# First attention of a fused two-layer block: scores as stacked fp32r products, and a ring of three weight buffers

**Profile.** How to read it: one execution, slowest core, us unless ns; L and a number is a source line. 1 busy time by engine, 2 the same in 40 slices (tenths; PEclk the granted TensorE clock), 3 DMA queues, 4 the chain that set the end, 5 groups by cost and what they waited for, 6 DMA issues and landing times.

```text
span 450.3 us, 7284 instructions; the slowest of 8 cores (448.2 to 450.3 us)
## 1 busy us (share of the span) xinstructions
PE 441.6 (98%) x2790; PEld 382.2 (85%) x2790; DVE 263.2 (58%) x447; ACT 252.2 (56%) x441; POOL 248.3 (55%) x140
## 2 busy tenths in 40 slices
PE   8899999999999999999999999999999999999997
PEld 7688887877788878877898999999999999876765
DVE  2797454336456466656646354497663345985572
ACT  3782673634424545779525566425444477877970
POOL 0005023303223404657935487986998868999874
PEclk9899999999999999999999999999999999999999
DMA  7980445133014032311842766656565668799611
GB/s 164 279 269 3 142 156 172 47 117 119 1 47 119 23 89 62 92 49 48 201 148 78 197 180 188 188 186 186 188 186 177 187 177 271 189 282 273 190 47 47
DMA packets 33481, 64.87 MB, mean 144 GB/s; under 512 B 3084, under 2 KB 22188, under 8 KB 33448
## 3 DMA queue, kind: packets, MB, share of 16 engines
q1 hardware_dynamic: 32904, 64.16, 49.1%
q10 hardware_dynamic: 544, 0.26, 0.2%
HBM read 61.79 MB, written 0.52 MB: 138 GB/s over the span
## 4 chain that ended last, share of the span: by engine, by line
PE 86%; POOL 5%; DVE 2%; ACT 2%; DMA 2%; issue 1%; SPq 0%; DVEq 0%
PE ps L1867 16%; PE ps L1868 15%; PE ps L1869 15%; PE ps L2251 9%; POOL weights_a L585 3%; PE ps L1895 3%; PE ps L2110 3%; PE ps L2084 3%; PE ps L1925 3%; PE ps L1911 3%; DMA xin<-in_x 2%; PE ps L2363 2%; PE ps L2444 2%; PE ps L2365 2%; PE ps L2364 2%; POOL weights_c L585 1%
## 5 line engine op out<-in xcount | busy, mean ns | idle before, releaser
L513 POOL TENSOR_TENSOR weights_a<-weights_in_a,weights_a 128x1024 fp32r<-128x1024 f32 x46 | 109.7, 2404 | 109.9 <-ACT weights_a L662 109.6
L1868 PE MATMUL ps<-xl,weights_a 128*128 128x258 f32 (+3 forms) x376 | 111.5, 297 | 0.0
L1868 PEld LDWEIGHTS ps<-xl,weights_a 128*128 128x128 f32 x376 | 71.1, 189 | 1.5
L1867 PE MATMUL ps<-xh,weights_a 128*128 128x258 f32 (+3 forms) x216 | 68.5, 317 | 0.0
L1869 PE MATMUL ps<-xh,weights_a 128*128 128x258 f32 (+3 forms) x216 | 66.3, 307 | 0.0
L662 ACT ACTIVATE weights_a<-weights_in_a 128x1024 fp32r<-128x1024 f32 x46 | 48.1, 1055 | 22.7 <-DMA weights_in_a<-in_w 22.7
L1226 DVE TENSOR_TENSOR split_a<-ps,split_a 128x512 fp32r<-128x512 f32 (+1 forms) x32 | 20.9, 654 | 55.2 <-ACT split_a L684 55.2
L1867 PE MATMUL ps<-xl,weights_a 128*128 128x258 f32 (+1 forms) x176 | 49.8, 283 | 0.0
L1869 PE MATMUL ps<-xl,weights_a 128*128 128x258 f32 (+1 forms) x176 | 49.5, 281 | 0.0
L1867 PEld LDWEIGHTS ps<-xh,weights_a 128*128 128x128 f32 x216 | 40.7, 188 | 7.1 <-issue 5.6
L1869 PEld LDWEIGHTS ps<-xh,weights_a 128*128 128x128 f32 x216 | 40.7, 188 | 2.1
(11 more groups left out here) (332 smaller groups left out, 1089.2 us busy)
## 6 DMA issues: line engine op xcount, KB each, us to landing
weights_in_a<-in_w SPq DMA_DIRECT2D x68, 512.0 KB, 3.8
weights_in_b<-in_w SPq DMA_DIRECT2D x22, 512.0 KB, 4.4
weights_in_c<-in_w SPq DMA_DIRECT2D x8, 512.0 KB, 6.7
xin<-in_x SPq DMA_DIRECT2D x5, 512.0 KB, 14.4
vback<-vtok SPq DMA_DIRECT2D x4, 448.0 KB, 3.5
xin<-in_x SPq DMA_DIRECT2D x3, 384.0 KB, 10.8
weights_in_a<-in_w SPq DMA_DIRECT2D x3, 384.0 KB, 11.9
xs<-in_x SPq DMA_DIRECT2D x1, 1032.0 KB, 12.0
```

Source lines behind the costliest of these rows:

```text
L513: pool.tensor_tensor(wlo[s][:, :, :], wraw[s][:, :, :], whf[s][:, :, :], ALU.subtract).then_inc(sig(f"w_lo{s}"), 1)
L1867: pe.matmul(dst, whi[s][:, k, :], a, start=(n == 0), stop=False)
L1868: pe.matmul(dst, whi[s][:, k, :], z, start=False, stop=False)
```

**Timings so far.**

- time, median of 3 runs: 452.75 us (452.23 to 473.55)
- the profiled execution: 452.09 us, span 450.3 us on its slowest core
- TensorE (PE) busy: 441.6 us, 98%
- VectorE, ScalarE, GpSimd busy: 263.2, 252.2, 248.3 us
- chain that ended last: PE 86%, POOL 5%
- score products (L1895): 64 instructions, from 72.4 to 221.1 us
- high part of a weight block (ScalarE, L662): 1,055 ns each, 46 of them
- low part of a weight block (GpSimd, L513): 2,404 ns each, 46 of them

**Reference program.**

```python
def stick_breaking_attention(q, k, v):           # first block, 8 heads of 64, 1,024 tokens
    for i in range(S // Q_BLOCK):                # query blocks of 128; a core owns one block
        z = einsum('bqhd,bkhd->bhqk', qb, kb) * scale
        mask = s_idx[None, :] < t_idx[:, None]
        log_1m_beta = where(mask, log_sigmoid(-z), 0.0)
        cum = cumsum(log_1m_beta, axis=-1)
        a = where(mask, exp(log_sigmoid(z) + cum[..., -1:] - cum), 0.0)
        outs.append(einsum('bhqk,bkhd->bqhd', a, vb))

def first_block(...):
    h = rmsnorm(x, norm_g)                       # 1,024 wide
    pool_v, pool_gate, sb_q, sb_k, sb_v, sb_gate, mem_q, mem_gate = split(h @ w_in)
    y_pool = pool_mixer(pool_v, ...) * silu(pool_gate)
    y_sb = stick_breaking_attention(sb_q, sb_k, sb_v) * silu(sb_gate)
    y_mem = memory_attention(mem_q, ...) * silu(mem_gate)
    return x + concat(y_pool, y_sb, y_mem) @ w_out

# second block: a short-convolution mixer, then sliding-window attention, unchanged here
```

**Change tried.** For pairs 1 to 3 the keys and queries are split into a high half (fp32r, ScalarE) and a low half (GpSimd). A head's keys are laid out as 128 rows, the high half on the head's own 64 rows and the low half on the other 64. Its queries come as two tiles: the high half on both row groups, and the low half on its own rows with zeros on the others. Two fp32r products of 128 rows a head then add the three terms high·high, high·low and low·high. Pair 0 keeps the fp32 products. The key tiles of pairs 1 and 3 take the place of the fourth weight buffer (`at(..., 88, ...)`), so the ring of this stage has three; `kraw` has two used slots. The high and low parts of several weight blocks are made at other places of the order; small loads (rope rows, gains) are moved, and output block `B_OUT1 + 1`, which has the fourth buffer, is loaded after the last scores.

```diff
+STAGE_SLOTS = 3
+RAW_SLOT = (0, 1, 1, 0)
...
-        return STAGE1.index(b) % EARLY
+        return STAGE1.index(b) % STAGE_SLOTS
...
+        pair_keys = {1: at("keys_13", 88, [2, S], F32R), 2: at("keys_2", 195, [2, S], F32R)}
+        pair_keys[3] = pair_keys[1]
+        pair_queries = {1: (at("queries_1_hi", 190.875, [2, BAND], F32R)[:, :, :], at("queries_1_lo", 188.8125, [2, BAND], F32R)[:, :, :]),
+                        2: (at("queries_hi", 147, [2, BAND], F32R)[:, :, :], at("queries_lo", 149, [2, BAND], F32R)[:, :, :]),
+                        3: tuple(xh[:, n, 0:2 * BAND].rearrange("p (h t) -> p h t", h=2) for n in range(2))}
...
             weights(B_OUT1 + 4)
-            weights(B_OUT1 + 1)
             weights(B_OUT1 + 2)
             weights(B_OUT1 + 3)
+            sy.wait_ge(sig("z_ready"), UNITS)
+            weights(B_OUT1 + 1)
...
+            def keys_lo(p):
+                if p == 1:
+                    pool.wait_ge(sig("msq_used"), KC)
+                else:
+                    b = B_MQ[1] if p == 2 else B_SG[0]
+                    pool.wait_ge(sig(f"w_lo{SLOT[b]}"), HALVES_TURN[b])
+                for h in range(2):
+                    own, other = rows_of(h), rows_of(1 - h)
+                    pool.wait_ge(sig("pair_hi"), 3 * p - 2 + h)
+                    pool.tensor_tensor(pair_keys[p][other, h, :], kraw[RAW_SLOT[p]][own, :],
+                                       pair_keys[p].bitcast(F32)[own, h, :], ALU.subtract).then_inc(sig("pair_lo"), 1)
+                    pool.wait_ge(sig("pair_lo"), 3 * p - 2 + h)
+
+            def queries_lo(p):
+                hi, lo = pair_queries[p]
+                ...
+                pool.wait_ge(sig("pair_hi"), 3 * p)
+                for h in range(2):
+                    own, other = rows_of(h), rows_of(1 - h)
+                    link(pool.tensor_scalar(lo[other, h, :], qraw[p % 3][other, CONV_HALO:], 0.0, None, ALU.mult))
+                    link(pool.tensor_tensor(lo[own, h, :], qraw[p % 3][own, CONV_HALO:], hi.bitcast(F32)[own, h, :], ALU.subtract))
+                pool.sem_inc(sig("pair_lo"), 1)
...
+            def keys_hi(p):
+                emptied(sc, f"k{p}0")
+                emptied(sc, f"k{p}1")
+                if p == 2:
+                    block_used(sc, B_MEM + 3)
+                for h in range(2):
+                    own = rows_of(h)
+                    sc.activation(pair_keys[p][own, h, :], kraw[RAW_SLOT[p]][own, :], ACT.Copy).then_inc(sig("pair_hi"), 1)
+
+            def queries_hi(p):
+                ...
+                for h in range(2):
+                    for rows in (0, 1):
+                        ins = sc.activation(pair_queries[p][0][rows_of(rows), h, :], qraw[p % 3][rows_of(h), CONV_HALO:], ACT.Copy)
+                ins.then_inc(sig("pair_hi"), 1)
...
+                if (u, at) == (1, 1):
+                    keys_hi(1)
+                if (u, at) == (1, 2):
+                    queries_hi(1)
...
+                if (u, at) == (5, 2):
+                    keys_hi(2)
+                if (u, at) == (6, 0):
+                    queries_hi(2)
...
+                if (u, at) == (8, 2):
+                    keys_hi(3)
+                    copy_hi(B_SG[1])
                 if (u, at) == (9, 0):
...
+                    queries_hi(3)
...
-                    copy_hi(B_MG[0])
                 if (u, at) == (11, 0):
                     halo_hi()
+                    copy_hi(B_MG[0])
...
                 if (u, at) == (13, 0):
                     memory_exp(2)
+                if (u, at) == (13, 2):
                     copy_hi(B_PG[0])
-                if (u, at) == (13, 2):
...
-                if u % 4 == 0:
-                    for use in (f"k{p}0", f"k{p}1", f"q{p}"):
+                if u and u % 4 == 0:
+                    pe.wait_ge(sig("pair_lo"), 3 * p)
+                if u == 0:
+                    for use in ("k00", "k01", "q0"):
...
                 for h in range(2):
-                    own = rows_of(h)
-                    ins = pe.matmul(ps[:, Z_BANK + h, c0:], qraw[p % 3][own, own_queries(u)],
-                                    kraw[p % 3][own, first:first + HALF - c0], start=True, stop=half == 1,
-                                    skip_group_check=True)
+                    own, z, at_keys = rows_of(h), ps[:, Z_BANK + h, c0:], slice(first, first + HALF - c0)
+                    if p == 0:
+                        ins = pe.matmul(z, qraw[0][own, own_queries(u)], kraw[0][own, at_keys], start=True, stop=half == 1,
+                                        skip_group_check=True)
+                        continue
+
+                    queries = slice(own_queries(u).start - CONV_HALO, own_queries(u).stop - CONV_HALO)
+                    for n in range(2):
+                        ins = pe.matmul(z, pair_queries[p][n][:, h, queries], pair_keys[p][:, h, at_keys], start=(n == 0),
+                                        stop=(n == 1 and half == 1), skip_group_check=True)
```

More of the change, by code:

```diff
@@ L248, in build @@
         h_y, h_sel = at("h_y", 186.5, [PAIRS, 2], F32), at("h_sel", 186.5625, [16], F32)
-        h_low, h_all = at("h_low", 147, [2 * PAIRS, 64], F32), at("h_all", 149, [2 * PAIRS, 64], F32)
+        h_low, h_all = at("h_low", 139, [2 * PAIRS, 64], F32), at("h_all", 141, [2 * PAIRS, 64], F32)
         ybuf = at("ybuf", 186.75, [KC, W], F32)
@@ L286, in build @@
         qsq, qrot = at("qsq", E0 + 7, [KC, 64], F32), at("qrot", E0 + 13, [KC, 16], F32)
-        rope_rows, gains = at("rope_rows", 195, [2, OWN], F32), at("gains", 196, [64], F32)
+        rope_rows, gains = at("rope_rows", 205, [2, OWN], F32), at("gains", 206, [64], F32)
         h2, h3 = (xh[:, :, 0:BAND], xh[:, :, BAND:2 * BAND]), (xl[:, :, 0:OWN], xl[:, :, OWN:2 * OWN])
@@ L292, in build @@
         ktab = cst[:, C_ZERO:C_ZERO + P]
-        turns, qgain = cst[:, C_PERM:C_PERM + 6 * ROT].rearrange("p (b w) -> p b w", b=3), at("qgain", 197, [64], F32)
+        turns, qgain = cst[:, C_PERM:C_PERM + 6 * ROT].rearrange("p (b w) -> p b w", b=3), at("qgain", 206.25, [64], F32)
         qnorm, rown = at("qnorm", D0 + 9.5, [3 * KC], F32), at("rown", D0 + 9.75, [2, 2], F32)
@@ L471, in _ @@
                 weights(b)
-            block_used(sy, B_MEM + 3)
-            sy.dma_start(rope_rows[0:ROT, :, :], rope[0:ROT, :, 0:OWN]).then_inc(sig("rope_in"), 16)
             for b in STAGE1[10:17]:
                 weights(b)
+            ready(sy, "mtok")
+            sy.dma_start(rope_rows[0:ROT, :, :], rope[0:ROT, :, 0:OWN]).then_inc(sig("rope_in"), 16)
             sy.wait_ge(sig("pw_zero"), 1)
@@ L486, in _ @@
             sy.wait_ge(sig("const_in"), 16)
-            sy.dma_start(ktab[:, 0:2 * ROT], ropeq).then_inc(sig("ktab_in"), 16)
-            sy.dma_start(qgain[:, :], gainq).then_inc(sig("gain_in"), 16)
+            sy.dma_start(ktab[:, 0:2 * ROT], ropeq).then_inc(sig("turns_in"), 16)
+            sy.dma_start(qgain[:, :], gainq).then_inc(sig("turns_in"), 16)
             weights(B_OUT1)
             weights(B_OUT1 + 4)
-            weights(B_OUT1 + 1)
             weights(B_OUT1 + 2)
             weights(B_OUT1 + 3)
+            sy.wait_ge(sig("z_ready"), UNITS)
+            weights(B_OUT1 + 1)
             for b in range(B_OUT1 + 5, SPLIT):
@@ L524, in memory_square @@
                 ins.then_inc(sig("msq_used"), 1)
+            def keys_lo(p):
[12 more added lines that the diff above has]
+                hi, lo = pair_queries[p]
+                if p > 1:
+                    b = B_K[3] if p == 2 else B_SG[1]
+                    pool.wait_ge(sig(f"w_lo{SLOT[b]}"), HALVES_TURN[b])
+                pool.wait_ge(sig("pair_hi"), 3 * p)
[4 more added lines that the diff above has]
+                pool.sem_inc(sig("pair_lo"), 1)
             def gate(n):
@@ L589, in _ @@
                 pool.memset(hq[n][:, :], 0.0).then_inc(sig("hq_zero"), 1)
-            pool.memset(vback[0][0:1, 0, :], 0.0).then_inc(sig("v_first"), 1)
+            pool.memset(vback[0][0:1, 0, :], 0.0).then_inc(sig("hq_zero"), 1)
             weight_lo(B_K[0])
@@ L601, in _ @@
                         memory_square(k)
+                if u == 1:
+                    keys_lo(1)
+                    queries_lo(1)
                 if u == 2:
                     weight_lo(B_K[2])
+                if u == 3:
                     weight_lo(B_Q[2])
-                if u == 3:
                     weight_lo(B_MQ[0])
-                if u == 4:
+                if u == 5:
                     weight_lo(B_MQ[1])
-                if u == 5:
+                    keys_lo(2)
                     weight_lo(B_K[3])
                 if u == 6:
+                    queries_lo(2)
                     weight_lo(B_Q[3])
                     weight_lo(B_SG[0])
-                if u == 7:
+                if u == 8:
+                    keys_lo(3)
                     weight_lo(B_SG[1])
                 if u == 9:
+                    queries_lo(3)
                     block_used(pool, B_K[3])
```

(58 more changed lines are left out.)

**Forecast.** TensorE was taken to bound the kernel in the first attention. From 452.75 us, 1.6 saved by the scores and 0.7 added for TensorE idling gave about 451.8 us, range 449.8 to 455.0.

**Outcome.** The kernel now needs 1.9% more time.

The changed kernel takes 461.88 us (median of 6 runs, 458.73 to 480.98) against 452.62 us before (6 runs). The ratio is 1.019, interval 1.015 to 1.023: slower by about 9 us (1.9% of 452.62 is 8.6). The profiled execution took 462.22 us, with a span of 460.4 us on its slowest core. The highest times of both kernels are disturbed runs; medians, here and in the experiments, include such runs and ratios leave them out, so gains are compared by the ratios.

A forecast was written before the change was run, and what follows sets the result against it.

The forecast's parts named there:

- TensorE bounds the attention: First attention, 200 to 225 us: TensorE busy 24.38 of 25.00 us, so other work is hidden only if TensorE never waits.
- The scores save 1.6 us: Scores of 12 of 16 units: nine save about 0.14 us each, three with 384 columns about 0.11 each.
- ScalarE and GpSimd have room for the splits: Splits of keys and queries: about 8 us a pair on GpSimd, thrice, with room to 180 us, none added after 200.
- The ring of three costs 0.7 us: Attention: blocks refill later, ScalarE, in order, holds the softmax while waiting for a landing; TensorE idles 0.7 us.
- no stage after the attention changes: Behind the first attention: no stage changes, so no term was added there.
- those that the forecast named: Weight blocks PG1, SG3 and PG0 in the attention, said to follow closer on their predecessor in the ring.
- The refill of 7.3 us: A ring block's landing 3.8 us, high part about 1.1 and low part 2.40, said to fit a unit of about 9 us.
- The route to a slower kernel: Attention: ScalarE stands at two or three late blocks, 2 us each, attention stalls, 457 us; slower by over 2%: chance 0.02.

**Why the prediction was wrong.**

The forecast was 451.8 us, a gain of 0.9 us, from 1.6 us that the new scores save and 0.7 us of waits for weight blocks. The kernel took 461.88 us against 452.62, by the ratio 8.6 us more. The main cause is two waits of TensorE that the new buffers and the new work of ScalarE set up, each followed on the slowest core by a stretch at its lower clock. With both mended the kernel took 453.56 us, ratio 1.0018 to the kernel before. The saving of the new scores was real and larger than forecast.

**TensorE bounds the attention: right.** It was full before, so each new wait lengthens the kernel. Nearly all of the loss lies between the first scores and the fourth output block; what follows took 197.54 us against 197.05.

**The scores save 1.6 us: right in kind, too small.** The forecast compared four fp32 instructions (1.06 us) with four fp32r products 0.23 us apart. It left out the edges: from the transposes ahead of the scores to the second product behind them, the time fell from 1.93 us (159.34 to 161.27) to 1.60 us (162.96 to 164.56). So a unit saves 0.33 us, not 0.14, at most 4.0 us over twelve units. With both stalls mended, core 5 had an attention stage of 165.21 us against 165.80 before, though its waits there came to 3.5 us in place of 1.0. Thus the products gave back about 165.80 + 2.5 - 165.21 = 3.1 us, an estimate.

**ScalarE and GpSimd have room for the splits: a step that failed.** The forecast priced GpSimd's share (8 us a pair; measured 4.85 us for two key halves and 3.0 for the queries) but gave ScalarE's share no price: 2.1 us for a pair's keys and 1.70 for its queries. And it counted room over the stage, not what stands behind each item in ScalarE's order. In the seventh unit of the attention the split of the third pair's queries (four copies, 1.70 us) and a weight copy (1.06 us) ran ahead of the copy of the transposed block that TensorE needed next. TensorE idled 1.43 and 0.78 us, and the granted clock of that stretch of 10 us fell to 0.85: seven instructions started 0.43 us apart, in place of 0.23. Moving the query split behind that copy, and nothing else, brought the kernel from 461.88 to 455.84 us (by the ratios a gain of 4.5 us), with TensorE at clock 1.00 in the same stretch.

**What a wait costs.** In the changed kernel all eight cores ran at the lower clock after the stall of 1.43 and 0.78 us. With only the output blocks' buffers mended the stall was the same, but five cores fell to the lower clock after it and three stayed at 1.00. Two cores with equal waits, one with the fall and one without, took 168.00 and 166.82 us for the attention, so the fall cost about 1.2 us on top. The Trainium skill, "TensorE: Matmul & The Clock Gate", section "What's actually happening", says that "the default state is throttled, and activity releases the throttle"; these traces agree in that the falls came after idle time, and add that the same idle time did not bring one on every core. The section "Wait — 56ns, not 53.3ns?" gives 426.7 ns between starts at 512 columns for the lower clock and 215.7 ns for the full one; the traces have 0.43 us, which agrees, and 0.23 us, a little more.

**The ring of three costs 0.7 us, and no stage after the attention changes: the step that failed most.** The forecast looked at the refill of blocks inside the attention alone. There its mechanism is real, and larger than 0.7 us: on the slowest core TensorE idled 0.77 us in the sixth unit and 1.04 us in the fifteenth because ScalarE stood at a block that had not landed. The second of these blocks, the last of the ring, is among those that the forecast named; it landed 4.7 us after its issue. (A unit of the attention lasts about 9.9 us, not 9.3: fifteen units, not sixteen, lie between the first scores at 72.42 us and the last unit's at 220.56. The refill of 7.3 us fits into that, and the waits came all the same, since ScalarE reached the copy before the block had landed.) But the forecast did not follow the buffers past the stage. With three in the ring, the buffer of the first output block is held by the pool gate until the last unit, so its load was issued at 236.06 us and not at 217.69. The second output block was issued at 241.59 us, last of the first five; TensorE waited 2.88 us for it and then ran a window at clock 0.86. The first four output blocks took 19.72 us in place of 15.07. Giving these blocks the buffers that are free first, and issuing them in that order, restored the 15.07 us (15.06 or 15.07 on all eight cores), and the kernel took 455.59 us (by the ratios a gain of 5.6 us). The ring of three with the old fp32 scores and no splits took 456.83 us: 4.4 us more than the kernel before, by the ratio, where 0.7 was forecast.

**Both together.** With the query split moved and the output blocks' buffers mended the kernel took 453.56 us, ratio 1.0018 (0.9997 to 1.0039) to the kernel before. So the two account for 7.8 us of the loss of 8.6. What keeps the new scores from showing as a gain is a row of smaller waits of TensorE in the attention: on that run's slowest core 5.4 us in all against 1.0 before. Of these, 0.77 and 1.67 us are again the ring, with ScalarE at a block that landed late; the other 3.0 us are waits for ScalarE, GpSimd and VectorE, most of them absent or shorter where the splits were left out, so the splits still cost something. Together these waits eat the 3.1 us.

**The route to a slower kernel was named, 457 us, with a chance of 2% for over 2%.** It had ScalarE stand at two or three late blocks for 2 us each, and attention stall behind it; 1.8 us of that came true on the slowest core. The larger losses were ScalarE busy with new work and TensorE itself at late blocks. The range ended at 455.0, so it left out the possibility that several such losses meet.

What stays open: whether the gains of the two edits overlap. By the ratios they are 4.5 and 5.6 us alone and 7.8 together, and the difference of 2.3 us is within the noise of the four ratios. The traces show one way in which they could be coupled: with the output blocks mended, three cores had no fall of the clock behind the stall, and the attention took 166.53 to 169.97 us, though nothing in it was changed; and the slowest of eight cores is what is timed. Open too is what two slots for the raw keys, in place of three, cost by themselves: the kernel with the ring alone had three again.

**What to carry to other kernels.**

When a buffer leaves a ring, follow every later user of all its buffers, past the stage where the ring works: write down when each buffer is read for the last time and give the next stage's first load the one that is free first. New work on an engine that is half idle is priced by what stands behind it in that engine's order; put it behind the item that the bounding engine waits for next. Where TensorE is full, price a wait at its length, and allow for a stretch at the lower clock after it (here 1.2 us, on some cores and not on others).

**What the runs showed of the hardware.**

- A group of 64-row fp32 products took more time at its edges too: 0.53 us passed from the transposes' start to the first of them, against 0.36 us to an fp32r product, and the product behind them was followed after 0.34 us in place of 0.23.
- A stall of 1.43 + 0.78 us was followed by half the clock (seven starts 0.43 us apart) on all eight cores of the changed kernel, and on five of eight when only the output blocks' buffers were mended; there the same stall left the granted clock at 1.00 on three cores. Where only a wait of 0.69 us was left, it stayed at 1.00 on all.
- The same four output blocks took 15.64 us on one core and 19.72 on another of one execution when their loads were issued from 231 to 236 us on, and 15.06 or 15.07 on all cores once they were issued some 13 us earlier. That the loads of the cores slow each other is a guess that no run here tests.
